# Value pages of the sample attention: one at every second weight chunk instead of two at every fourth

## The diff under test

`VALUE_AT` gets eight offsets, two chunks apart and beginning at 25, where it had four, four chunks apart and beginning at 27. At each of them TensorE multiplies one page where it multiplied two, and one chunk later ScalarE issues the load of one page where it issued two. The pages, their order, their buffers and the arithmetic stay as they were.

```diff
-VALUE_AT = (27, 31, 35, 39)
+VALUE_AT = (25, 27, 29, 31, 33, 35, 37, 39)
...
                 for n, at in enumerate(VALUE_AT):
                     m = due(c, at)
                     if m is not None:
-                        past_values(m, 2 * n)
-                        past_values(m, 2 * n + 1)
+                        past_values(m, n)
...
                 for i, at in enumerate(VALUE_AT):
                     m = due(c, at + 1)
-                    if m is not None and m * NPG + 2 * i + 2 < DEC * NPG:
-                        load_value(m * NPG + 2 * i + 2)
-                        load_value(m * NPG + 2 * i + 3)
+                    if m is not None and m * NPG + i + 2 < DEC * NPG:
+                        load_value(m * NPG + i + 2)
```

## The program it belongs to

```python
def trunk_layer(h, p, pos, attend, w_in, ...):
    rq, rk, rv, rg, fq, fk, fv, logf, gr, gf = branch_inputs(h, w_in, b_f, pos)   # h @ w_in, 2048 x 11272
    o_r, s_new, o_f = attend(rq, rk, rv, fq, fk, fv, logf)                        # retention and softmax attention
    ...                                                                          # projections, gates, norms, FFN

def fox_sample(q, k_new, v_new, logf_new, k_past, v_past, logf_past):
    c = jnp.cumsum(jnp.concatenate([logf_past, logf_new], axis=1), axis=1)
    ...
    s_past = jnp.einsum('bqhd,bkhd->bhqk', q, k_past)
    ...
    p = jax.nn.softmax(sc, axis=-1)
    return jnp.einsum('bhqk,bkhd->bqhd', p[..., :p_len], v_past) + jnp.einsum('bhqk,bkhd->bqhd', p[..., p_len:], v_new)

# k_past, v_past: cache_k[page_table], cache_v[page_table]; 8 samples x 8 pages of 128 rows x 8 heads x 128, f32
```

## The kernel as it stood

| | us |
|---|---|
| median of 3 runs | 1797.14 |
| lowest, highest | 1796.45, 1797.60 |
| the profiled execution's own time | 1797.64 |
| its span in the trace | 1796.0 |

### Its profile

The page is one execution under the profiler, slowest core; times in us unless marked ns, Lnnn a source line. Parts: engine busy times, 40 slices in busy tenths (PEclk is TensorE's granted clock), DMA queues, the critical chain, the costliest instruction groups (busy, mean ns, idle before and its releaser), DMA issues.

```text
span 1796.0 us, 37818 instructions
## 1 busy us (share of the span) xinstructions
PE 1746.6 (97%) x14256; PEld 1694.4 (94%) x14256; DVE 1027.8 (57%) x2131; ACT 771.1 (43%) x906; POOL 113.6 (6%) x174
## 2 busy tenths in 40 slices
PE   6999999999999999999999999999999999999997
PEld 5999999989888999999899999999999999999996
DVE  6447685775766535665665655654444444444456
ACT  5444433434433334343554566543333443444331
POOL 3001100000101000000010011100000000000000
PEclk9999999999999999999999999999999999999998
DMA  7558688797899975555365799975555565555552
GB/s 215 155 184 290 203 291 296 258 319 253 295 349 361 324 228 194 164 188 185 119 200 176 234 291 292 291 224 170 182 184 178 176 187 175 179 182 188 187 180 69
DMA packets 319349, 395.95 MB, mean 220 GB/s; under 512 B 14872, under 2 KB 291976, under 8 KB 318976
## 3 DMA queue, kind: packets, MB, share of 16 engines
q1 hardware_dynamic: 289712, 289.14, 51.2%
q0 software_dynamic: 19968, 71.77, 11.7%
q10 hardware_dynamic: 9568, 33.68, 5.3%
HBM read 380.67 MB, written 13.84 MB: 220 GB/s over the span
## 4 chain that ended last, share of the span: by engine, by line
PE 87%; DVE 5%; DMA 4%; ACT 2%; issue 1%; ACTq 0%; DVEq 0%; POOLq 0%; SPq 0%
PE acc L574 27%; PE acc L579 27%; PE acc L575 27%; DMA raw<-in_w_in 3%; DVE pagesum L1429 1%; PE X L703 1%; DVE wlo L499 1%; DMA page<-in_cache_k 1%; ACT whi L494 1%; PE X L535 0%; PE X L929 0%; PE X L818 0%; PE X L811 0%; DVE sqR L1583 0%; PE X L951 0%
## 5 line engine op out<-in xcount | busy, mean ns | idle before, releaser
L499 DVE TENSOR_TENSOR wlo<-raw,whi 128x1024 fp32r<-128x1024 f32 (+1 forms) x552 | 661.7, 1203 | 589.9 <-ACT whi L494 583.6
L494 ACT ACTIVATE whi<-raw 128x1024 fp32r<-128x1024 f32 (+1 forms) x552 | 571.8, 1040 | 679.1 <-PE acc L579 581.8
L574 PE MATMUL acc<-x_hi,whi 128*128 128x264 f32 x1664 | 415.2, 285 | 6.2 <-POOL x_lo L1992 3.5
L575 PE MATMUL acc<-x_lo,whi 128*128 128x264 f32 x1664 | 414.7, 285 | 0.0
L574 PE MATMUL acc<-hT_hi,whi 128*128 128x264 f32 x1408 | 360.7, 291 | 0.0
L575 PE MATMUL acc<-hT_lo,whi 128*128 128x264 f32 x1408 | 352.5, 286 | 0.0
L574 PEld LDWEIGHTS acc<-x_hi,whi 128*128 128x128 f32 x1664 | 313.5, 188 | 6.8 <-issue 4.1
L575 PEld LDWEIGHTS acc<-x_lo,whi 128*128 128x128 f32 x1664 | 314.9, 189 | 0.0
L574 PEld LDWEIGHTS acc<-hT_hi,whi 128*128 128x128 f32 x1408 | 266.9, 190 | 8.0 <-issue 6.9
L575 PEld LDWEIGHTS acc<-hT_lo,whi 128*128 128x128 f32 x1408 | 268.0, 190 | 0.6 <-issue 0.5
L579 PE MATMUL acc<-x_hi,wlo 128*128 128x264 f32 x1664 | 239.8, 287 | 0.0
(11 more groups left out here) (361 smaller groups left out, 1513.0 us busy)
## 6 DMA issues: line engine op xcount, KB each, us to landing
raw<-in_w SPq DMA_DIRECT2D x256, 512.0 KB, 4.2
raw<-in_w_in SPq DMA_DIRECT2D x176, 512.0 KB, 6.7
page<-in_cache_k POOLq DMA_DIRECT2D x64, 512.0 KB, 6.1
page<-in_cache_v ACTq DMA_DIRECT2D x64, 512.0 KB, 6.2
raw<-in_w_out SPq DMA_DIRECT2D x32, 512.0 KB, 4.4
raw<-in_w_pg SPq DMA_DIRECT2D x32, 512.0 KB, 4.6
raw<-in_w_ret_proj SPq DMA_DIRECT2D x16, 512.0 KB, 3.5
raw<-in_w_fox_proj SPq DMA_DIRECT2D x16, 512.0 KB, 3.4
```

The lines of the kernel that those rows point to most:

```text
L494: nc.scalar.activation(whi[:, s, 0:k, :], raw[:, s, 0:k, :], ACT.Copy).then_inc(S["hi_made"], 1)
L499: nc.vector.tensor_tensor(wlo[:, s, 0:k, :], raw[:, s, 0:k, :], whi[:, s, 0:k, :].bitcast(F32), ALU.subtract).then_inc(S["lo_made"], 1)
L574: mm(acc[c.acc][:, m, 0:T], w, xh[:, c.kt0 + t, :], start=c.first and t == 0, stop=False)
L575: mm(acc[c.acc][:, m, 0:T], w, xl[:, c.kt0 + t, :], start=False, stop=False)
```

## Timing with the edit

About level: a run takes 0.21% more time than it did.

| | before | after |
|---|---|---|
| median of 11 runs, us | 1797.62 | 1802.82 |
| lowest, highest, us | 1795.25, 1800.51 | 1801.57, 1805.14 |
| span of the profiled execution, us | 1796.0 | 1800.6 |

The ratio is 1.0021, with a 95% interval of 1.0012 to 1.0030. By the medians the change costs 5.2 us; the ratio stands for 3.8 us, its interval for 2.2 to 5.4 us, and the two profiled executions differ by 4.6 us. So the kernel is slower, clear of the scatter, and by the ratio the amount lies on the border between "within 0.2%" and "slower by over 0.2%".

What follows compares the result with a forecast made beforehand. The prediction took TensorE to bound the kernel from roughly 225 to 686 us, where the change acts. Its terms, 5.0 - 0.9 - 3 = +1 us, rounded up to +2, gave 1799 us, range 1794 to 1803.

Steps and rivals of the forecast that it cites:

- TensorE sets the end where the value pages are multiplied: From roughly 225 to 686 us TensorE bounds the kernel, busy 96% of even the stretch with DMA share 1.03.
- The price of a block, 28 x 0.18 = 5.0 us: Each added block of value pages costs TensorE about 0.18 us for going in and out; 28 of them add 5.0 us.
- Four of the new blocks that fall in with other work: About four new blocks fall behind chunks already carrying retention or state work, leaving 28 that pay 0.18 us each.
- 0.9 us of the blocks' cost hidden in the crowded stretch: From 475 to 548 us the chain runs through transfers, hiding the cost of five blocks, -0.9 us.
- 3 us given back by smoother loads: Single loads return a third of the maxima's wait in crowded stretches and most of the value pages' wait, -3 us or so.
- The waits for the page maxima "come from VectorE's order and stay": TensorE's waits for the softmax's page maxima, beyond the part credited to smoother loads, come from VectorE's order and remain.

## Looking back

### Why the time came out at the upper edge of the forecast, and which terms were off

**The cause of the 5.2 us.** The change makes TensorE leave the weight stream twice as often, 64 times instead of 32. Going out and back costs about 0.32 us each time, even for next to no work. A trace cut into weight chunks, each with its undisturbed length (TensorE waits for nothing) and the waits on top, shows 9.8 us more of undisturbed length and 5.1 us less of waits. The kernel before, with value pages in pairs, given 32 more blocks of one tiny matmul each, had 9.6 us more in its undisturbed chunks and took 1805.08 us. With all but the first two value loads left out, single pages took 11.8 us more than pairs (1803.93 against 1792.12).

**That TensorE sets the end where the value pages are multiplied: held.** Late in the sample attention four chunks took 12.90 us before and 13.22 us after at full granted clock, and no later chunk without a wait made the difference up.

**The price of a block, 28 x 0.18 = 5.0 us: little more than half of what it was.** The prediction counted 28 additional blocks that TensorE enters and leaves. It read 0.99 us for the sixteen records of a pair and took 0.50 us for each page "however they are grouped". But the 0.99 us hold the way in. A page alone takes 0.56 us, one behind other small matmuls 0.43 us. To the 0.20 us that the next weight matmul takes more (0.32 for 0.12) come 0.13 us that were hidden in the pair's number: 0.33 us a block. The 0.18 us are about what the way out costs alone. Rows that would have told stood in the trace of before: a chunk without other work took 2.95 us, with two pages 4.02 us, with the matmuls of the retention states 4.02 us, with both 4.88 us. So two pages behind other small matmuls cost 0.86 us; alone they cost 1.07 us and 0.11 us more in the next chunk, 0.32 us more in all.

The Trainium skill, on the page "TensorE: Matmul & The Clock Gate", section "Step-by-step: what each phase is for", says that in a stream of matmuls the drain of one overlaps the filling of the next, so that they follow one another closer than each lasts. The trace agrees for the stream: records of 285 ns, the ends of which are modelled, begin 0.12 us apart. What part of the 0.33 us at a block's two borders is such lost overlap, no run here shows.

**Four of the new blocks that fall in with other work and cost nothing extra: two did.** At the two chunks with retention states a page cost its own 0.43 us only (4.02 to 4.45 us). At the two chunks with retention matmuls behind it the page cost 0.75 us, in full. 30 blocks at 0.33 us make 9.9 us, and 9.8 were measured.

**0.9 us of the blocks' cost hidden in the crowded stretch, where transfers set the pace: not settled.** With 32 tiny blocks put into the kernel with pairs, the waits were 1.5 us less in all. From 487 us on, in the crowded chunks 119 to 136, they were 3.2 us where they were 4.4, which would fit; but a wait of 1.7 us came up at another sample's maxima, and it is one trace against one.

**3 us given back by smoother loads: the size was low, and the reason given is not shown.** 5.1 us of waits went: 4.5 us of them outside the chunks in which VectorE is behind because of the retention's normalisation, nearly all from 485 to 555 us. That they were caused by the value loads is shown: without those loads the kernel with pairs took 5.8 us less, and its waits outside those chunks were 0.2 us. The term was worked out from 15.9 us of waits for the softmax's page maxima, but that sum counts weight loads and matmuls both; the matmuls alone waited 7.0 us. Of these, 4.0 us stood in one chunk behind the normalisation and stayed at 3.9 us with the value loads left out. The next, 2.4 us at 549.6 us, did come from a late key page, for which VectorE had waited 5.15 us.

That issuing the loads singly removed the waits is not shown: with pages multiplied in pairs and loads spread over two chunks the kernel took 1801.04 us and waited 18.6 us, more than before; with pages multiplied singly and loads in pairs it took 1803.83 us and waited 13.0 us. In both, some pages had one chunk less between the load and the use, so that neither separates the spacing of the loads from the time that they have. In the three traces with single multiplications and all loads the waits outside the chunks behind the normalisation are 0.6, 2.1 and 2.4 us; in the three with pairs and all loads they are 5.1 to 6.1 us. So the return goes with the single multiplication, with two reservations. The trace with 2.1 us, of the kernel with each sample's first page two chunks later, has 7.6 us more, for a late value page and the lower clock behind it, among the chunks that are left out here. And the largest single wait that went, the 2.4 us at 549.6 us, was down to 0.3 us with pairs and spread loads and to 0.7 us with pairs and tiny blocks. The slower pace may have a part: the kernel with the tiny blocks absorbed 2.4 us of its 9.6 by the medians, the changed one 4.6 of its 9.8. What gives the time back is open; each kernel has one trace, and differences of 1 us between them, and single waits of 2 us, are not told from chance.

**The waits for the page maxima "come from VectorE's order and stay": they moved.** Before, TensorE met VectorE's lag behind the retention's normalisation at the maxima, in a chunk of 8.22 us, and at the sums of the states and a value page behind them, in chunks of 6.16 and 7.09 us. After, it meets it at the first value page, which now stands one chunk behind the probabilities, in chunks of 6.11 and 9.75 us. With the clock's part it is 11.55 us before and 10.95 us after. About 1.7 us of the 11.55, at a value page, went when the value loads were left out. With the changed kernel's first page moved back to two chunks later, those two chunks were short again, but the waits grew by 5.1 us and the kernel took 1805.27 us. Most of these waits were for pages that the move left only one chunk to land in (4.6 us the longest), so whether the backlog alone would have been paid in full again is not shown.

Set side by side, the forecast sum of 5.0 - 0.9 - 3 = +1.1 us was wrong by +4.8 us in the blocks and -1.2 us in all that was to be hidden or given back (5.1 us against 3.9). The errors have opposite signs, so that 1799 us lay only 3.8 us from the measured 1802.8. The direction was right, the size was not: +2 us were forecast and 5.2 us measured by the medians. That 1802.8 us still falls within the stated 1794 to 1803 us, by 0.2 us, is in part luck, as single executions ran from 1801.57 to 1805.14 us.

### What to carry to other kernels

Where one engine runs a stream and does small work between its pieces, price the interruption apart from the work: compare the same piece of work alone, behind other small work, and in twos. Half of a pair's cost is not the cost of half a pair. A wait that follows another engine's backlog may only move when the work that meets it is moved: here 11.55 us became 10.95. When an edit moves a use, look at what it does to the time that the load before it has. Cut a trace into the chunks that both kernels run, and the account of the work closes to tenths of a microsecond, below what the timed medians can tell apart; the account of the waits is that of one execution.

### What the runs showed of the hardware

A switch between weight matmuls into `acc` and small matmuls into `X` costs 0.33 us at full granted clock, even for one matmul of 2 columns of weights by 8 columns: its two records take 0.13 us in the chain, and the next weight matmul takes 0.32 instead of 0.12 us.

A wait of TensorE can be paid twice. Stretches of the kernel before: a chunk with a 4 us wait in it and the chunk behind it.

```profile
354.40:362.62 8.22, 4.20 (x44) 3.37 (x42) 6.23 (x37) 2.28 (x3) 1.56 (x4) 1.00 0.90 312
362.62:367.13 4.51, 4.51 (x26) 4.51 (x25) 4.41 (x8) 0.00 (x0) 0.51 (x1) 0.62 0.90 273
```

The second chunk has no wait of its own, but a mean granted clock of 0.62, so it ran mostly at 1.2 GHz of the 2.4, and took 4.51 us where the same chunk takes 2.99. The wait cost 4.2 us and then 1.5 more. In the changed kernel with each sample's first value page two chunks later, a chunk of 9.71 us had a wait of 4.6 us for a value page, and the one behind it had a mean clock of 0.52:

```profile
491.00:496.32 5.32, 5.32 (x28) 5.32 (x25) 1.17 (x3) 0.00 (x0) 1.95 (x3) 0.52 1.06 383
```

It took 5.32 us where an undisturbed one takes 3.02. Not every wait is followed by this. In the kernel before, a wait of 2.4 us for the maxima ended at 549.6 us, and the next chunk ran at full clock and took the usual 2.99 us:

```profile
549.67:552.66 2.99, 2.99 (x25) 2.99 (x25) 1.25 (x2) 1.06 (x1) 0.54 (x2) 1.00 0.89 257
```

The Trainium skill, page "TensorE: Matmul & The Clock Gate", section "HAM oscillation — how this bites in real kernels", tells of waits for transfers after which TensorE starts again at the low clock. The 5.32 us chunk agrees; the 4.51 us chunk shows the same behind a wait for VectorE.
